# Short convolution of two tiles taken in turns, output states stored first, and new engine orders

### What does this kernel compute?

```python
def _shortconv_block(x, conv_buf, w_in, conv_w, w_out):
    z = x @ w_in                                   # (B, T, 3*D_CONV)
    bg, cg, v = z[..., :D_CONV], z[..., D_CONV:2 * D_CONV], z[..., 2 * D_CONV:]
    c, new_buf = _causal_dwconv(conv_buf, cg * v, conv_w)
    y = (bg * c) @ w_out
    return y, new_buf
...
        x = x + _rmsnorm(m, norm_mix_post[i])
        f = _swiglu(_rmsnorm(x, norm_ffn_pre[i]), ffn_w_gate[i], ffn_w_up[i], ffn_w_down[i])
        x = x + _rmsnorm(f, norm_ffn_post[i])
```

### What was edited?

The chunks of both tiles are put in one order, in which tile 1 follows tile 0 three chunks behind (`sc_order`). The four sets of cells are given out by the place in that order, and the waits for a cell follow it. The key by which the streams are ordered is changed in the same way. The copy of the halo in front of tile 0's normed input is made ahead of the norm's products and no longer behind them, in the short convolution and in the early norm of the RG-LRU. The store of the output states is issued ahead of the last tile's output stores. The three order strings and the tail of `FILLS` are new; the list of fetches is not changed.

```diff
+SC_LAG = 3
...
 PE_ORDER = (
-    "p0a2a3a0a1b2e4b3e5e6e7b0a2a3q4f5f6b1f7f4a2a3e5b0e6e7e4b1b2b3c0c1f5f6f7f4c0c1g5g6d2g7g4d3d0d1c2c3h5h6h7h4050001g6g7g4g502"
...
+    "p0a0a1a2a3e4e5e6e7b0b1b2b3f4f5q6f7a0f6a1a2a3b0b1e4e5e7e6b2b3f4f5f7f6c0c1c2c3d0g4g5g7g6d1d2d304050706c0c104050706h4h5h700"
...
 FILLS = (
-    "0123456789abcd013542abcd879601abc3542d879601abc3542d879601abc3542d876901abc3542d876901abc35426901dc835401dc5401dcab72683"
...
+    "0123456789abcd0135ab4cd28796014cd35ab28796014cd35ab28796014cd35a2b8769014cd35a2b8769014cd35a26b8901d43c57a2869013c57a2d4"
...
-        def sc_cells(c):
-            lo = (0, 9, 22, 31)[c % 4]
+        sc_order = sorted((c + SC_LAG * n, n, c) for n in range(NTILE) for c in range(KC))
+        sc_rank = {(n, c): i for i, (_, n, c) in enumerate(sc_order)}
+
+        def sc_cells(n, c):
+            lo = (0, 9, 22, 31)[sc_rank[n, c] % 4]
...
         def sc_before(g, n, c):

-            return (n, g, c - 4) if c >= 4 else (0, g, c + 4) if n else None
+            i = sc_rank[n, c]
+            return (sc_order[i - 4][1], g, sc_order[i - 4][2]) if i >= 4 else None
...
-                        yield (g, 3, n, c, t)
+                        yield (g, 3, c + SC_LAG * n, n, t)
...
-                        act.wait_ge(proj_mm[c // 2], v_proj(g, 1, KC - 1))
+                        act.wait_ge(proj_mm[sc_rank[n, c] // 2], v_proj(g, 1, KC - 1))
...
+                if i == 1 and n == 0:
+                    dve.wait_ge(const_set, 3)
+                    dve.wait_ge(sc_saved, g)
+                    if g:
+                        dve.wait_ge(sc_mm[0], v_sc(g - 1, KC - 1, 2))
+                    dve.tensor_copy(HN[:, 0, :, 0:HALO], HSAV[:, 1, :, :]).then_inc(halo_done[0], 1)
+                    yield at + (n, 2)
...
-                        dve.tensor_copy(HN[:, 0, :, 0:HALO], HSAV[:, 1, :, :]).then_inc(halo_done[0], 1)
...
-                    if L and n == 0 and j < 18:
-
-                        dve.wait_ge(scg_done[1], v_scu(g, 4 + j // 9))
+                    if L and j < 18:
+
+                        _, m, c = sc_order[12 + 2 * n + j // 9]
+                        dve.wait_ge(scg_done[m], v_scu(g, c))
...
+                        if parts == 4:
+                            sp.wait_ge(out_state, out_count.value)
+                            sp.dma_start(out=ostout[:, :, :], in_=OST[:, :, :]).then_inc(ost_out, 16)
+                            yield (0,)
                         for h in range(parts):
                             sp.wait_ge(x_done[n], v_x(g, 3, h))
...
-                sp.wait_ge(out_state, out_count.value)
-                sp.dma_start(out=ostout[:, :, :], in_=OST[:, :, :]).then_inc(ost_out, 16)
-                yield (0,)
```

More of the change, by code:

```diff
@@ L55 @@
 PE_ORDER = (
-    "p0a2a3a0a1b2e4b3e5e6e7b0a2a3q4f5f6b1f7f4a2a3e5b0e6e7e4b1b2b3c0c1f5f6f7f4c0c1g5g6d2g7g4d3d0d1c2c3h5h6h7h4050001g6g7g4g502"
-    "03000106c207c3d0d104d0d1h5h6h7h40203000105060704020300111516171411121305160007040102030506000714010203050600171411121315"
-    "161710140112131516171014111213151617000401021315161710141112131516170004010203050607000401120305060700040112131516171014"
-    "111203150617101411021315061700040201030506070002040115030600050702010403000615121711151304000211160705141013120116171514"
@@ L60 @@
[L60 to L71, removed]
@@ L72 @@
-    "170306050012030407061501101213141716151110121403171516130102010200010402050001041716121510111314071602050001030407020605"
-    "100103040702161511101314171612151110131417061205010003041716121511101314171612050100031417061215111013141716121511101314"
-    "170612151100030407160205010003040706120511101314"
+    "p0a0a1a2a3e4e5e6e7b0b1b2b3f4f5q6f7a0f6a1a2a3b0b1e4e5e7e6b2b3f4f5f7f6c0c1c2c3d0g4g5g7g6d1d2d304050706c0c104050706h4h5h700"
+    "g6g4h5g7c2c3g5d0d1d2d306h4h7h5h60001040705020306000114171512131614100117050203060400010507120306040001050703161214101115"
@@ new lines @@
+    "161713121410111506070302140001051617131204000115161713121410111516171312141011151617131214101115060703020400110506070302"
+    "040001150617131214001115061703020400010506070304020005011603070604000205131113171411161713141015160201171413101605120117"
+    "1314100506020107041300151612111714131005160201070403050006p201070403150006010704031215q01611121714a0a1a2a315161714e5e6c0"
+    "e7e4c1c2c31516b0g7g4g5b1g714b2b31517f6f4f500f71116d0d1141507d216000107d3h410h411h7h41506a0a1a2070405c0c1e6e7e4e5a3161704"
@@ new lines @@
+    "05c200c3g6b0070405020306101714151210131706140512100317060405121013g7g61415020013g70604b1b2b305f7f6f4d0f7d1d2d306h4h5h700"
+    "h60104051702030600010405120703161001141517031216111004150703121614170311000512060304070001050206031407000105020603040710"
+    "111512161314171011151216131417101115121613141710010502161314171011150206030407000115121613141710111512161304070001050206"
+    "030417000105020603040710011512161304171001150206040307000105020406030017010207050403060002111714111517131011141516021317"
@@ new lines @@
+    "1004010502030607001401151213161710141105030502061017141113p500121617041103000206070401050310020607a0a1a2a314151612q31714"
+    "15101612171411e51310161207e4e5e61103100207141516c0c103021417051603g4g7g5g6c2c3b0b1b2b31417d0d1d2f5f6f4f7d305060407101501"
+    "0610h4150711h6h400h517a016a114a2a305e7e60011e4e5170614c0c1c2c31517060400g5010604g5g6g7100112131506b0b107b204d0f6f5f7b3d1"
+    "04d2d3f605h7h4h600h70102130415060007010204030516001711121403151610071112141315161700010204001305060701020400050603070102"
@@ new lines @@
+    "041005060307010214101516131711141210151613171114121005060307010402001516030701041210151613170114121015060307010412101516"
+    "030701040200151613171114121015060317011412101506131711041200061503070104020005060307041102050100060703141512141115060004"
+    "121117161203000501161413171210151116141312070001051603141712101115161304170200010504060307020011050406030712000105040603"
+    "121710111514161312171011151406030207000105040603020700010504060302070011151416131217101115141613121710111514060312071011"
@@ L75 @@
+    "151416131217100105041603020700111514061312171011"
 )
 ACT_ORDER = (
[L77 to L84, removed]
@@ L85 @@
-    "000000000000011001101101110011111011001100000011000010101000110000001000000000011101100011001100100111111111111111101101"
-    "001001100111111110001111110010111111111111100110000000000000000110011111111"
+    "ppppzppeaaaaaqaaaaabqqqfbbbbbbabbbeaaaabfbbbbbbababcbaaagccccccc0000c00d00c000000c0000dddhd0cccg0cdddddd00cccccdddhddddd"
+    "d00001101111111111111101101010001100101111110010011011111111111100011000000000000000011001101101111001111011001100001100"
+    "001001110011111011100100111000000000000001111110111101111001111pp10100000pp11qq00101qq11e1a1aaaaaaaaacccgcc1b1bbb0b1fccc"
@@ new lines @@
+    "ccdbbbbb10d0d1dd1hddddda00aaaa1ec0gcaaaaa00101110110011cc10cccccc0000fb0bbb0bbbbbdb00dddhd00d00ddd00d0010100000010000000"
+    "000011110011101101100111100111111111111111011100100101100000111111111111101110000111111000011000000000000000011001101101"
+    "11001111101110010000110000001100111011111000000000000000010000110011p1p011011111111011111111pp010100110q0qe111qqa1111a11"
+    "0aaaaaaaa10101c01ccccgcccccbf1bbbb0bbbbdb010d10ddd1hddddad10aaaa10eaaaaa1c0c0gccc10ccccc00100b00bbbf00dhbbbdb0d0d00dddd0"
@@ L87 @@
+    "0bb00dd10011100000000000000001100110110111100111101111111111111111000110101000011000111111111000010011101100110000000000"
+    "001111100000011011011100111111101101100011001100001001110010110000100001111111000100000001111110111110110011111010100011"
+    "001000011111110000000000111111111010011110000001100000000111111001111111111"
 )
 DVE_ORDER = (
-    "zzpppppppppaaaaaaaabbbbbbbbeaaaaaaaaqqqqqqqqebbbbbbbbeefccccccceceefffffefddddddddeeeffcfceffccccccggggggh0q00g0000ddddd"
-    "ddd00000000hhgggghhhhhh0hh0hg0001110110101000111111110001111111111100111111000000100011110000100001100000000010100100100"
@@ L91 @@
[L91 to L98, removed]
@@ L99 @@
-    "00111111110001111100111111111000100000110011111111"
+    "pzzpppppppppaaaaaaaaebbbbbbbbeeeeeqaaaaaafaaqqqbbbbffbbbbqqqqfffccccccccefqdfffeeeeeffdddddddgcccccccc000ggg000h0ggddddd"
+    "dddghh00000000hhhggggghhh0h0hh000111011011000011111111000111111100011001111111111111000000000001000011000000000010111100"
+    "0110100000001000011111111000001001111010001111111111000011111111111111100010000111000000001111pp0ppp00000pp111111110qqqq"
+    "0p1pppp1p0qqq1qaaaqaaaa1aqqp1qqccccecccc1eebbebbbbbbee1g1f1dddddddd0gggggfff0ff11h10aaaaaaaahhh0hhccccecc1cc00bbbbee0e0e"
@@ new lines @@
+    "e10111011001101ggggbbbbggddddddddff0ffffh00hhhhh000000010000110000000011101101101010101001111111100001111111111110011110"
+    "001111110000000000001000001100000000011011000011011000000011000110110011001000101100110011001111110111111100000001111100"
+    "0000001111p111ppp0p01110111010ppp0pp0ppp111011q111qqq0aaa1aa1aa1apqqqqq1qq1qq1111e0ee10e1ecccccccccc01e0gbbbbbbbb1gggggd"
```

(38 more changed lines are left out.)

### What did one profiled run look like?

The page is one execution under the profiler, slowest core; times in us unless marked ns, Lnnn a source line. Parts: engine busy times, 40 slices in busy tenths (PEclk is TensorE's granted clock), DMA queues, the critical chain, the costliest instruction groups (busy, mean ns, idle before and its releaser), DMA issues.

```text
span 1513.3 us, 24015 instructions; the slowest of 8 cores (1505.6 to 1513.3 us)
## 1 busy us (share of the span) xinstructions
PE 1453.4 (96%) x9410; PEld 920.0 (61%) x9410; DVE 776.7 (51%) x1362; ACT 734.6 (49%) x1251; POOL 158.7 (10%) x304
## 2 busy tenths in 40 slices
PE   4779999999999999999999999999999999999996
PEld 2445666665666666666666566666666666666664
DVE  4886321576753576532077586783542127763203
ACT  3887212445662587521244575895551133453122
POOL 2011110101011001011010101010101100101100
PEclk9989999999999999999999999999999999999998
DMA  9799792949686739879382968566959836585912
GB/s 180 127 145 154 119 160 43 155 66 159 129 140 100 111 68 185 181 112 154 57 140 45 184 128 140 84 116 136 177 105 160 130 60 109 86 138 89 153 25 89
DMA packets 48354, 183.01 MB, mean 121 GB/s; under 512 B 5360, under 2 KB 5488, under 8 KB 47728
## 3 DMA queue, kind: packets, MB, share of 16 engines
q0 software_dynamic: 43200, 157.31, 66.3%
q1 hardware_dynamic: 5040, 24.16, 4.8%
HBM read 329.58 MB, written 9.14 MB: 224 GB/s over the span
## 4 chain that ended last, share of the span: by engine, by line
PE 89%; DMA 5%; DVE 4%; ACT 1%; issue 1%; POOL 0%; SPq 0%; DVEq 0%; POOLq 0%; ACTq 0%
PE PS L140 89%; DMA WR<-wts 3%; DVE AR L140 2%; DMA Y<-xin 1%; DVE Y L140 1%; DVE X L140 1%; DVE HNT L140 0%; ACT AR L140 0%; DMA X<-xin 0%; ACT L140 0%; ACT RSTD L140 0%; POOL WR L150 0%; ACT SQ L140 0%; DVE G L140 0%; ACT Y L140 0%
## 5 line engine op out<-in xcount | busy, mean ns | idle before, releaser
L140 PE MATMUL PS<-HNT,WR 128*128 128x355 bf16 (+4 forms) x6144 | 963.8, 317 | 25.3 <-DMA WR<-wts 12.3
L140 PEld LDWEIGHTS PS<-HNT,WR 128*128 128x128 bf16 x6144 | 603.1, 98 | 372.8 <-issue 21.1
L140 PE MATMUL PS<-AR,WR 128*128 128x355 bf16 (+1 forms) x2304 | 360.4, 313 | 2.9 <-ACT AR L140 2.6
L140 DVE TENSOR_TENSOR AR<-SIL,PS 128x355 bf16<-128x355 f32 (+1 forms) x264 | 137.7, 524 | 360.2 <-PE PS L140 327.4
L140 PEld LDWEIGHTS PS<-AR,WR 128*128 128x128 bf16 x2304 | 222.8, 97 | 130.3 <-ACT AR L140 2.9
L150 POOL DMA_DIRECT2D WR<-wts x300 | 158.5, 530 | 1275.1 <-PE PS L140 1248.9
L140 ACT ACTIVATE SIL<-PS 128x355 f32<-128x355 f32 (+1 forms) x264 | 122.3, 467 | 346.1 <-PE PS L140 311.2
L140 ACT ACTIVATE SQ<-PS 128x355 bf16<-128x355 f32 (+1 forms) x192 | 90.8, 473 | 213.4 <-PE PS L140 200.2
L140 PE MATMUL PS<-G,WR 128*128 128x355 bf16 (+1 forms) x768 | 122.9, 317 | 4.4 <-ACT AR L140 4.4
L140 DVE TENSOR_TENSOR SQ<-SQ 128x710 bf16<-128x710 bf16 (+3 forms) x112 | 52.7, 473 | 144.6 <-ACT SQ L140 143.0
L140 ACT ACT_TABLE_LOAD x94 | 120.6, 1283 | 6.7 <-PE PS L140 3.4
(11 more groups left out here) (46 smaller groups left out, 427.8 us busy)
## 6 DMA issues: line engine op xcount, KB each, us to landing
WR<-wts POOLq DMA_DIRECT2D x300, 512.0 KB, 10.2
yout<-X SPq DMA_DIRECT2D x10, 710.0 KB, 10.9
Y<-xin SPq DMA_DIRECT2D x8, 710.0 KB, 9.3
HNT<-xin SPq DMA_DIRECT2D x4, 1420.0 KB, 13.7
X<-xin SPq DMA_DIRECT2D x4, 355.0 KB, 5.9
X<-xin SPq DMA_DIRECT2D x2, 710.0 KB, 13.7
yout<-X SPq DMA_DIRECT2D x4, 355.0 KB, 2.9
ostout<-OST SPq DMA_DIRECT2D x1, 408.0 KB, 3.2
```

The source lines that it names most:

```text
L140: ins = make(*args, **kw)
```

### How long did it take before?

| what | value |
|---|---|
| median of three runs (lowest, highest) | 1536.83 us (1513.91, 1724.27) |
| the profiled execution's own time | 1514.91 us |
| its span (slowest core) | 1513.3 us |
| TensorE busy | 1453.4 us (96%) |
| VectorE, ScalarE busy | 776.7 us, 734.6 us |
| granted TensorE clock, mean of that core | 0.989 |
| last output stores (355 KB), issue to landing | 2.9 us |
| store of the output states (408 KB), issue to landing | 3.2 us |

### What was expected?

TensorE was taken to bound the kernel wherever the change acts. The profiled 1514.9 us less about 1.5 (short convolution), 2 (start) and 1 us (end) gave about 1510 us, range 1497 to 1533 us.

### Faster or slower?

New time over old: 1.0054, so slower.

The changed kernel is slower: its time is 1.0054 of the kernel before, with a 95% interval of 1.004 to 1.0068, which is about 8 us of 1515. Some executions of either kernel fall into a slower state, and the ratio leaves those out, while the plain medians (1523.57 us after, 1536.83 us before) do not and can't be compared. The profiled execution after took 1521.86 us, the one before 1514.91 us.

The account below looks back on a forecast made before the run.

Parts of the forecast that it names:

- The step that failed: Short convolution of all three groups, 210 to 1400 us: the change can remove at most TensorE's 6.1 us of waits.
- The weights and cells that the change frees earlier: Cells handed over in turns and weights freed earlier relieve engines and queues off TensorE's path; gain 1 to 2 us.
- The way to slower that it named: Tile 1's first chunk waits 5.6 us for normed input per group, start's 12.3 doubles: about 1543 us; over 2% slower, 0.04.
- The start: Idle stretch before 210 us: new order gives 2 us, either sign beyond that; unchanged fetch list sets the weight waits.
- The end: State store, issued after the last output store before, now goes ahead of it; about 1 us comes off.

Follow-up runs that it names:

- run 558: Not a follow-up run but a verb and a count: the slowest core of the kernel before had run 558 matmuls from 330 to 420 us.

### Why was the prediction wrong?

The prediction was 1510 us, 4.9 below the profiled 1514.9, within 2% with a chance of 0.91. Within 2% was right and the way was wrong: the kernel is slower by 0.54% (0.4 to 0.68). That it stayed so close is partly luck, as a gain of about 6 us and a loss of about 14 came together.

**The main cause** is the part from group 0's first feed-forward block on: tile 1 three chunks behind tile 0, and the orders planned for it. With the new start and the state store kept and only this part put back, the kernel took 0.9959 of the time before; with it, 1.0054: 14 us. With the start put back and this part kept, it took 1.0081. Counted in matmuls, the loss lies right behind each short convolution: 6.0 us in group 0, 2.6 in group 1, 4.6 in group 2.

In groups 1 and 2, tile 0's output projection formerly ended with five of tile 1's chunks still to run (120 matmuls, 18 us), and they covered the two norms and the sum in front of tile 0's feed-forward block. Now 64 matmuls are left there. In group 2 that passage takes 13.7 us from its first norm matmul to the first matmul of the block, and the 64 matmuls fill 9.9 us of it; TensorE waits 1.6 us and then runs single matmuls behind VectorE's products. Putting the old short convolution back in group 2 alone gave about 6 us back, by the ratios 1.0012 and 1.0054. For group 1 the account is read from its trace and was not run.

In group 0 that passage had the same 64 matmuls in the kernel before, and took as long (13.8 us, now 13.4, on core 6), so it explains nothing there. What is new is a wait of 3.7 us (mean of eight cores, at most 0.6 before) for the squares of the next group's input, in front of its norm. The new orders set that norm 16 matmuls earlier on TensorE, and put the squares ahead of the first SiLUs on ScalarE, which then stood 5.35 and 4.53 us for the input on core 6. With ScalarE's and VectorE's order put back here alone, the wait was 2.4 us and the kernel took 1.0032, about 3 us less. The rest of group 0's loss is argued from the trace: the earlier place of the norm, and a lower clock (0.94 from 330 to 420 us on core 6, 0.98 before).

**The step that failed**: the prediction took the 6.1 us of waits in the saturated part as all that could change there, and so put the waits that a new order can add at nothing in its sum. It is a bound on the gain and none on a loss. On the slowest cores the waits there went from 6.1 to 11.7 us, and the three stretches behind the short convolutions lost 13.2 us, counted in matmuls. A stretch without waits means that the order covers its chains, and a change that takes work out from behind a chain, or moves an instruction ahead of its input, makes waits where there were none. The weights and cells that the change frees earlier were rightly seen as off the path, so there was next to nothing to gain; that should have raised the chance of slower.

**The way to slower that it named** was near but had the wrong place: it feared that tile 1's input would be late at the front of the short convolution (its price comes to 1544 us by its own terms, not 1543). The waits came at the back, in front of tile 0's feed-forward block (1.1 to 1.8 us and a row of short ones) and at the norm of the next group's input.

**The start** was put at 2 us; TensorE was 38.5 matmuls ahead at 200 us, mean of eight cores, 5.9 us, and the kernel with the new start and the old short convolution was 6.2 us faster as a whole, 4.9 without the 1.3 us of the end. The weight waits moved little and both ways (8.4 to 13.9 us after on four cores, 10.5 to 12.3 before). The waits for squares fell (7.6 to 8.7 us, from 12.7 to 13.9), and those for the arena rose (12.6 to 14.1 us, from 7.0 to 7.3). The prediction saw that the fetch list sets the weight waits and gave too little to the rest.

**The end** was right: about 1 us forecast, 1.3 us measured from the last sum to the end of the span (4.0 before, 2.7 after).

**What stays open**: whether the lag itself or only the order around it costs. One other order for group 2, with tile 0's projection ahead of tile 1's last four chunks, was worse (1.0201), with 16.4 us of waits for VectorE and ScalarE.

### What carries over to other kernels?

Before two tiles are brought closer together, look at which chain of the first tile (norm, sum, rescale) the second tile's work is covering now, and compare its length with what will be left behind it. Before such a chain is called the cause, look for it at the same place of the kernel before: in group 0 it stood there already, and was as long. An engine that never waits in the profile before has no slack to give: the waits that are read there bound the gain of a new order and say nothing about its loss. And in a fixed order, an instruction that needs a transfer belongs behind the work that doesn't, by the landing times of a trace taken under load; on ScalarE and VectorE that was worth about 3 us here.

### What did the hardware show that was not expected?

A short wait can cost more than its length. From 330 to 420 us the changed kernel's TensorE waited for 5.8 us on its slowest core, 3.7 more than the slowest core before, and yet it ran 515 matmuls where that one had run 558, 6.5 us fewer at 0.152 us each: 83.96 us of busy time at 0.163 us a matmul, after 87.69 us at 0.157 before. On core 6 of the changed kernel the clock stood at 0.65 and 0.66 in the 10 us behind a wait of 1.14 us with single matmuls after it. In group 2 the like waits, 1.59 us and single matmuls, left the mean clock at 1.00 from 1300 to 1365 us on three of the eight cores and at 0.97 on five, and in group 0 of the kernel before, the same pattern left the mean from 330 to 420 us at 1.00 on four cores and at 0.96 to 0.98 on the others. So it may or may not cost this.
